# Order of VectorE's work at the boundaries into sublayers with unscaled input

## What was changed

In VectorE's program of the boundary, in the branch for unscaled input, the split of the second waiting unit moves from ahead of tile 0's differences to behind them. It stays ahead of tile 1's update. Nothing else differs.

```diff
                 post_norm(0)
                 if unscaled(p):
+                    to_h(p, 0)
                     lo(lead)
-                    to_h(p, 0)
                     post_norm(1)
                     to_h(p, 1)
                     return
```

## The computation

```python
def rmsnorm_2(x, w):
    xf = x.astype(jnp.float32)
    y = xf * lax.rsqrt(jnp.mean(xf * xf, axis=-1, keepdims=True) + NORM_EPS)
    return (y * w.astype(jnp.float32)).astype(x.dtype)

def swiglu_2(x, w_in, w_out):
    g, u = jnp.split(x @ w_in, 2, axis=-1)
    return (jax.nn.silu(g) * u) @ w_out

# second_block, layer i
h = h + 0.5 * rmsnorm_2(swiglu_2(rmsnorm_2(h, gn[0]), ffn1_w_in[i], ffn1_w_out[i]), gn[1])
hn = rmsnorm_2(h, gn[2])
...                      # m = hgrn2_mixer, diff_attention or pool_mixer of hn
h = h + rmsnorm_2(m, gn[3])
h = h + 0.5 * rmsnorm_2(swiglu_2(rmsnorm_2(h, gn[4]), ffn2_w_in[i], ffn2_w_out[i]), gn[5])
```

## Baseline

| | |
|---|---|
| time, median of 3 runs | 2827.46 us (2825.9 to 2834.72) |
| profiled execution: time, span | 2831.45 us, 2829.7 us |
| mean granted TensorE clock | 0.971 |
| busy: TensorE matmul, VectorE, ScalarE, GpSimd | 94%, 60%, 46%, 7% |
| chain that ended last: TensorE, VectorE, ScalarE | 83%, 8%, 5% |
| VectorE, split of a unit (w_lo) | 425 times, mean 2278 ns |
| ScalarE, rounding of a unit (w_hi) | 425 times, mean 1897 ns |

### Profiler output for the unedited kernel

How to read it: one execution, slowest core, us unless ns; L and a number is a source line. 1 busy time by engine, 2 the same in 40 slices (tenths; PEclk the granted TensorE clock), 3 DMA queues, 4 the chain that set the end, 5 groups by cost and what they waited for, 6 DMA issues and landing times.

```text
span 2829.7 us, 45301 instructions
## 1 busy us (share of the span) xinstructions
PE 2649.7 (94%) x18577; PEld 2471.8 (87%) x18577; DVE 1700.0 (60%) x1894; ACT 1299.4 (46%) x1623; POOL 199.6 (7%) x333
## 2 busy tenths in 40 slices
PE   4879989799999899999999799999889999989998
PEld 4869989699899898998999699899879989889898
DVE  6757865565555676556556555555565555577654
ACT  3544346443444565344435443444444353455533
POOL 2210002100100112000001000000010000011000
PEclk8989999899999999999999999999999999999999
DMA  8638954375565444655554355465455555544553
GB/s 286 211 125 300 329 179 142 113 252 179 173 205 190 140 155 135 204 188 176 189 182 142 104 185 186 156 208 183 136 177 197 182 184 180 178 131 146 168 189 119
DMA packets 349162, 509.52 MB, mean 180 GB/s; under 512 B 9056, under 2 KB 302119, under 8 KB 344935
## 3 DMA queue, kind: packets, MB, share of 16 engines
q1 hardware_dynamic: 343216, 493.42, 52.0%
q0 software_dynamic: 3808, 11.66, 1.2%
q10 hardware_dynamic: 2006, 2.60, 0.3%
HBM read 505.80 MB, written 1.84 MB: 179 GB/s over the span
## 4 chain that ended last, share of the span: by engine, by line
PE 83%; DVE 8%; ACT 5%; issue 2%; DMA 1%; POOL 1%; DVEq 0%; ACTq 0%; POOLq 0%
PE B L535 18%; PE B L536 18%; PE B L537 18%; PE Y L535 8%; PE Y L537 8%; PE Y L536 8%; DVE w_lo L1777 2%; ACT w_hi L1262 2%; DVE h_lo L1843 1%; ACT junk L1273 1%; DVE tmp L1805 1%; DVE x L1808 1%; DMA raw<-in_w_ada 1%; ACT h_hi L1322 1%; DVE M L1787 0%
## 5 line engine op out<-in xcount | busy, mean ns | idle before, releaser
L1777 DVE TENSOR_TENSOR w_lo<-raw,w_hi 128x2048 fp32r<-128x2048 f32 x425 | 967.7, 2278 | 446.1 <-ACT w_hi L1262 444.6
L535 PE MATMUL B<-h_hi,w_hi 128*128 128x256 f32 x3728 | 1061.4, 285 | 18.4 <-DVE h_lo L1787 7.5
L1262 ACT ACTIVATE w_hi<-raw 128x2048 fp32r<-128x2048 f32 x425 | 805.0, 1897 | 593.6 <-PE B L537 539.9
L536 PE MATMUL B<-h_lo,w_hi 128*128 128x256 f32 x3728 | 1056.6, 283 | 0.0
L537 PE MATMUL B<-h_hi,w_lo 128*128 128x256 f32 x3728 | 1056.2, 283 | 0.0
L535 PEld LDWEIGHTS B<-h_hi,w_hi 128*128 128x128 f32 x3728 | 712.2, 191 | 25.0 <-issue 12.7
L536 PEld LDWEIGHTS B<-h_lo,w_hi 128*128 128x128 f32 x3728 | 709.5, 190 | 4.1 <-issue 0.5
L537 PEld LDWEIGHTS B<-h_hi,w_lo 128*128 128x128 f32 x3728 | 710.8, 191 | 0.0
L535 PE MATMUL Y<-w_hi,a_hi 128*128 128x512 f32 x812 | 319.5, 394 | 0.9 <-DVE M L2307 0.5
L537 PE MATMUL Y<-w_hi,a_lo 128*128 128x512 f32 x812 | 318.9, 393 | 0.0
L536 PE MATMUL Y<-w_lo,a_hi 128*128 128x512 f32 x812 | 317.9, 392 | 0.0
(11 more groups left out here) (311 smaller groups left out, 2632.4 us busy)
## 6 DMA issues: line engine op xcount, KB each, us to landing
raw<-in_ffn_w_in SPq DMA_DIRECT2D x176, 1024.0 KB, 5.1
raw<-in_ffn_w_out SPq DMA_DIRECT2D x88, 1024.0 KB, 4.9
raw<-in_w_gate_up SPq DMA_DIRECT2D x44, 1024.0 KB, 5.2
raw<-in_hgrn_w_in SPq DMA_DIRECT2D x32, 1024.0 KB, 5.3
raw<-in_w_ada SPq DMA_DIRECT2D x24, 1024.0 KB, 5.3
M<-in_w_ada SPq DMA_DIRECT2D x24, 1024.0 KB, 7.9
raw<-in_w_down SPq DMA_DIRECT2D x22, 1024.0 KB, 5.1
raw<-in_w_in SPq DMA_DIRECT2D x14, 1024.0 KB, 5.5
```

The source lines that it names most:

```text
L535: pe.matmul(o, lh, rh, start=first, stop=False)
L536: pe.matmul(o, lh, rl, start=False, stop=False)
L1262: act.activation(w_hi[st.n % RING][:, 0:n], raw[st.r % RING][:, 0:n], ACT.Copy).then_inc(unit_rounded, 1)
L1777: dve.tensor_tensor(w_lo[s][:, 0:n], raw[st.r % RING][:, 0:n], w_hi[s][:, 0:n].bitcast(F32), ALU.subtract).then_inc(unit_split, st.step("" ...
```

## A guess before measuring

TensorE was taken to bound the kernel (busy 94% of the span, 83% of the chain), waiting for VectorE at the ten boundaries. Nine losses of 1.2 us, about 11 us, gave 2838 us, range 2832 to 2843; slower by over 0.3% had 0.66.

## On the chip

The kernel now needs 0.61% more time.

| | before | changed |
|---|---|---|
| time, median of 6 runs | 2827.89 us (2825.9 to 2834.72) | 2847.16 us (2842.25 to 2850.74) |
| ratio, 95% interval | | 1.0061 (1.005 to 1.0073) |
| profiled execution: time, span | 2831.45 us, 2829.7 us | 2845.05 us, 2843.2 us |
| GpSimd busy | 199.6 us | 218.6 us |

The kernel became 0.61% slower, about 17 us (14 to 21 us by the interval; the two medians lie 19.3 us apart). On the page of the changed kernel two things differ from before: TensorE's part of the chain fell from 83% to 81%, and GpSimd, which got no new work, shows 19 us more busy time (share of the span in brackets).

What follows compares the result with a forecast made beforehand.

Steps and rivals of the forecast that it cites:

- TensorE starts some 0.35 us earlier at a boundary: At the boundary shown, tile 0's first four differences start at about 2630.9 instead of 2631.4, so TensorE starts some 0.35 us earlier.
- The split runs until 6.36 us after tile 0's update: On VectorE at the boundary shown, tile 0's differences end at about 2633.15, then the moved split runs to 2635.45.
- Tile 1's update follows the split at once, and ends 1.25 us later than before: On VectorE, tile 1's update (2.60 us) runs from the split's end to 2638.0, 1.25 us later than in the old order.
- The 1.2 us at nine boundaries make 11 us: Sum over the boundaries: each of nine ends about 1.2 us later, together about 11 us.
- One boundary, into SwiGLU 1b, has room: One of the ten boundaries loses nothing, because VectorE idles 3.85 us there after the update.
- The other side, that tile 1's delay hides behind the matmuls or is given back later: Rival: only the 0.35 us gains at ten boundaries remain, about 2824 us; within 0.3% was given 0.29.

## Looking back

### Why the prediction had the direction right and the size wrong

**Main cause.** At each of the ten boundaries between sublayers that the change touches, VectorE's split (the subtraction of 2.28 us that makes w_lo of a 128x2048 weight unit) was moved from a wait into the path of tile 1, and there it also holds up GpSimd's norm factor of tile 1. The first difference of tile 1 came 1.9 us later at nine of the ten boundaries, 17.2 us in all by the two traces, against a measured 0.61% of 2827.89 us = 17.3 us. When tile 1's update took tile 0's factor, which was ready, the new order cost 1.04 us at each of these nine; the other 0.87 us are the held factor's. So order and hold make about half of the loss each. The times agree roughly: without the wait the new order cost 0.29% (0.18 to 0.39%), but the same use of tile 0's factor in the old order took 0.14% off (0.05 to 0.23%), and only 1.5 us of that lie at the boundaries.

- *TensorE starts some 0.35 us earlier at a boundary: right.* At the boundary into SwiGLU 3b its first product came 3.20 us after tile 0's update instead of 3.53 us. That gain is lost again at the transposes of tile 1, where TensorE now waits 1.64 us.
- *The split runs until 6.36 us after tile 0's update: right.* It ended at 6.28 us. In the old order it ran in VectorE's wait for the transposes and the rounding of tile 0; in the new one VectorE idles 1.93 us there. With half of the split put back into that wait, the time was only 0.19% above the old order's, and tile 0's differences began as early as in the new order.
- *Tile 1's update follows the split at once, and ends 1.25 us later than before: this step failed.* VectorE waited another 0.73 us for the norm factor from GpSimd, and the update ended 1.94 us later. In the old order that factor was ready 5.04 us after tile 0's update, ahead of the split's forecast end, and the forecast left out that the split would hold it up. GpSimd's multiply-add on one column took 2.13 us instead of 0.19 us, and ended 0.06 us behind the split. With the split made to wait for the factor it took 0.19 us, with a split of half the length 1.06 us. When tile 1's update took tile 0's factor, it started right behind the split and ended 1.10 us later than in the old order, the first difference of tile 1 came 1.07 us later at this boundary instead of 1.90 us, and the kernel took 2838.0 us, which is the time that had been forecast for the whole change.
- *The 1.2 us at nine boundaries make 11 us: mis-sized, in the main by that step.* It was 1.9 us at nine: 1.04 us by the order, where 1.2 us had been forecast, and 0.87 us by the hold, which had no term.
- *One boundary, into SwiGLU 1b, has room: the sum held, by luck.* Its delay grew by 0.03 us. But the room of the old order was TensorE's slow stretch in that execution. In the profiled execution before, the granted clock was 0.50 (1.2 GHz) in the stretch 1629 to 1632 us and 0.78 in the next, while TensorE ran the products ahead of tile 1. In the changed kernel the clock was low there too, but for fewer of these products: 0.68 in the stretch 1632 to 1636 us, and 1.00 (2.4 GHz) from 1636 us on, and TensorE waited 1.53 us for tile 1 there, near the 1.64 us at 3b. With tile 0's factor in the new order the clock was 1.00 from 1629 us on, and the first difference came after 10.70 us as at other boundaries, where the old order had taken 11.51 us. In the kernel before and in the changed one TensorE had idled 2.7 us for tile 0's update right ahead of this. An estimate from the 9.65 us that the old order took at like boundaries: without the low clock this one would have lost about 1.9 us too. In windows of the kernel before and then of the changed one (stretch, its length, busy us of TensorE's matmuls, weight loads, VectorE, ScalarE, GpSimd, granted clock, DMA share, GB/s):

```profile
1629.00:1632.00 3.00, 2.94 (x14) 2.97 (x15) 2.20 (x5) 1.94 (x4) 0.75 (x2) 0.50 0.92 339
1632.00:1635.40 3.40, 3.40 (x25) 3.40 (x25) 1.25 (x2) 0.00 (x0) 0.00 (x0) 0.78 0.02 8
```

```profile
1632.00:1636.00 4.00, 3.48 (x20) 2.77 (x18) 3.68 (x9) 3.58 (x10) 1.40 (x1) 0.68 0.02 4
1636.00:1640.00 4.00, 2.53 (x22) 2.32 (x20) 3.19 (x3) 0.00 (x0) 1.29 (x2) 1.00 0.55 169
```

- *The other side, that tile 1's delay hides behind the matmuls or is given back later: no.* From the first of these boundaries on, the profiled execution took 17.9 us more, and the growth at the boundaries is 17.2 us of it.

The missing price stood in the trace of the old order. At the end of the same boundary into 3b GpSimd has another small multiply-add there, on two columns, and VectorE runs a split over it (timelines of GpSimd and of VectorE, kernel before):

```profile
2642.92 2.21 POOL L2561 TENSOR_SCALAR stat<-stat 128x2 f32<-128x2 f32 x1
...
2642.79 2.29 DVE L1777 TENSOR_TENSOR w_lo<-raw,w_hi 128x2048 fp32r<-128x2048 f32 x1 [1.91 <-ACT w_hi L1262]
```

It takes 2.21 us and ends at 2645.13, 0.05 us behind the split. At the boundary into mixer 1m the same operation starts ahead of the split and takes 0.19 us:

```profile
1501.76 0.19 POOL L2561 TENSOR_SCALAR stat<-stat 128x2 f32<-128x2 f32 x1
...
1502.11 2.29 DVE L1777 TENSOR_TENSOR w_lo<-raw,w_hi 128x2048 fp32r<-128x2048 f32 x1 [1.02 <-ACT w_hi L1262]
```

The list of GpSimd's operations by shape gives it a mean of 1799 ns over the ten boundaries, against 194 ns for the multiply-add on one column of the norm factor. Read beside each other, these rows say that a split makes GpSimd's small operations as long as itself, and the new order put one of them, on the critical path, under a split.

The Trainium skill, page "SBUF — State Buffer", section "Who interferes with whom", says that a VectorE instruction with two inputs in SBUF contends with a GpSimd instruction that reads SBUF, because its second input comes over the read interface that the two share, and that the shared pair of ports is an exclusive lock. The trace agrees in the lengths: the split reads raw and w_hi, both in SBUF, and GpSimd's operation ended 0.06 us after it, with the whole as with the half split; that the port is the reason, no run here shows by itself. The same section of the Trainium skill says that an instruction with at most one SBUF input, outside the two-port modes, doesn't contend. The trace agrees here too: in the old order GpSimd's operation ran in 0.19 us at 2633.29, within tile 0's differences (2631.36 to 2633.51), whose first input is in PSUM.

### What to carry to other kernels

When an operation is moved, look not only at what waits for it on its own engine, but at what runs on the other engines at its new place: here VectorE's split, with two inputs in SBUF, stretched GpSimd's operation of 0.19 us to 2.13 us, and about half of the loss was in that. An operation that fills a wait for another engine costs little where it stands; moved behind that wait, the same work of 2.28 us put off tile 1 by 1.04 us at each of nine boundaries, as VectorE then idled 1.93 us ahead of it. The price of such a collision could be read here before the change, from the same kind of operation that already collides somewhere: look for a tiny operation whose mean is far above that of its like.

### What the runs showed that was not expected

- GpSimd's operation on one value per partition lasted as long as VectorE's split beside it: 2.13 us under a split of 2.28 us, 1.06 us under one of 1.21 us, 0.19 us under none.
- GpSimd's 19 us of added busy time (199.6 to 218.6 us) are no work: ten such holds of 1.9 us each, at all ten boundaries.
- The granted clock at one boundary differed from one profiled execution to the other (ahead of tile 1 of 1b 0.50 and then 0.78 before, 0.68 and then 1.00 after), so that slack read from a stretch at the lower clock may not be there in the next execution.
